# Sigmoid by exponential and reciprocal instead of exponential, logarithm, exponential, with context attention work placed ahead of the expert transposes

### What is the reference?

```
def _moe(h, w_router, b_router, w1, w3, w2):
    ...
    for e in range(N_EXPERTS):
        he = jax.nn.silu(h @ w1[e]) * (h @ w3[e])
        out = out + gates[:, e:e + 1] * (he @ w2[e])
    return out

def ab_layer(x, xc, mod, mod_c, w_in, w_out, ...):
    ...
    if update_ctx:
        oac = ctx_attention(qac, kac, vac).reshape(b, l, -1)
        obc = ctx_attention(qbc, kbc, vbc).reshape(b, l, -1)
        mixc = jnp.concatenate([oac, obc], axis=-1) * jax.nn.silu(gc)
        xc = xc + gate_c * (mixc @ w_out)
```

### Which lines change?

The second and third ScalarE step of every sigmoid are replaced by two VectorE operations (add 1, reciprocal), for the experts (128x256) and for the four context gates (128x512). All work of `CTX_WORK_TURNED` moves into `CTX_WORK`, ahead of the turn. The two context gates that ran at experts 10 and 11 run at 9 and 10, their weights `ab3_ctx` are loaded one expert earlier and into slot 7 instead of 0, and the slots of experts 9 to 15 and of `ab0` are dealt anew. The context half of the output projection waits for the mixed values of all its eight parts before its first product instead of before its fifth.

```
-        load_ab("ab0", 0, 512, 7)
+        load_ab("ab0", 0, 512, 6)
...
         EXPERT_SLOTS = [(5, 0, 3), (4, 1, 2), (6, 5, 0), (4, 1, 6), (0, 1, 2), (6, 0, 1), (2, 6, 0), (1, 7, 2), (6, 0, 1),
-                        (7, 2, 6), (1, 7, 2), (6, 1, 7), (2, 6, 0), (1, 7, 2), (6, 0, 1), (7, 2, 6)]
-        ctx_slot = {"ab1_ctx": 7, "ab2_ctx": 2, "uq_ctx": 7, "ab3_ctx": 0}
-        CTX_LOADS_BEHIND = {(1, 2): "ab1_ctx", (3, 1): "ab2_ctx", (3, 2): "uq_ctx", (9, 2): "ab3_ctx"}
+                        (2, 6, 0), (1, 2, 6), (0, 1, 2), (7, 6, 0), (1, 2, 6), (7, 0, 1), (2, 6, 7)]
+        ctx_slot = {"ab1_ctx": 7, "ab2_ctx": 2, "uq_ctx": 7, "ab3_ctx": 7}
+        CTX_LOADS_BEHIND = {(1, 2): "ab1_ctx", (3, 1): "ab2_ctx", (3, 2): "uq_ctx", (8, 2): "ab3_ctx"}
...
-        CTX_WORK = {1: [("pj0", 2)], 2: [("pj0", 3)], 3: [("pj1", 2), ("pj1", 3), ("cT", 2)], 4: [("heads", 2)],
-                    5: [("gT", 2)], 6: [("hT", 2)]}
-        CTX_WORK_TURNED = {3: [("cT", 3)], 5: [("gT", 3)]}
+        CTX_WORK = {1: [("pj0", 2)], 2: [("pj0", 3)], 3: [("pj1", 2), ("pj1", 3), ("cT", 2), ("cT", 3)], 4: [("heads", 2)],
+                    5: [("gT", 2), ("gT", 3)], 6: [("hT", 2)]}
...
-        CTX_FIRST, CTX_GATES_AT = 7, (10, 11)
+        CTX_FIRST, CTX_GATES_AT = 7, (9, 10)
         for e in range(CTX_FIRST, NE):
             g = e - CTX_FIRST
-            CTX_WORK[e] = ([("turns", g - 1)] * (g > 0) + [("scores", g)] * (g < 8)
+            CTX_WORK[e] = ([("turns", g - 1)] * (g > 0) + [("scores", g)] * (g < 8) + [("values", g - 1)] * (g > 0)
                            + [("gate", n) for n in range(2) if CTX_GATES_AT[n] == e])
-            CTX_WORK_TURNED[e] = [("values", g - 1)] * (g > 0)
...
                 turn_ff(ff_turned)
-                ctx_work(CTX_WORK_TURNED.get(e, []))
                 landed_expert(e, 2)
...
-                    if k == 4:
-                        pe.wait_ge(c_mixed, 10)
...
-            pe.wait_ge(c_mixed, 8)
+            pe.wait_ge(c_mixed, 10)
             for n in range(3):
                 out_rows(n)
...
-            def sigmoid(step, at):
-                act.activation(act1, up_b[:, 0:256], ACT.Exp, scale=-1.0).then_inc(step, 1)
-                act.wait_ge(step, at + 1)
-                act.activation(act1, act1, ACT.Ln, bias=ones[:, 0:1]).then_inc(step, 1)
-                act.wait_ge(step, at + 2)
-                return act.activation(act1, act1, ACT.Exp, scale=-1.0)
...
             def ctx_gate(n, dst):
                 ps = banks.wait(act, f"ga{n}")
-                link(act.activation(dst, ps[:, :], ACT.Exp, scale=-1.0))
-                link(act.activation(dst, dst, ACT.Ln, bias=ones[:, 0:1]))
-                act.activation(dst, dst, ACT.Exp, scale=-1.0).then_inc(ctx_gate_exped, 1)
+                act.activation(dst, ps[:, :], ACT.Exp, scale=-1.0).then_inc(ctx_gate_exped, 1)
...
                 act.wait_ge(up_done, e + 1)
-                sigmoid(sig_step, 2 * e).then_inc(silu_done, 1)
+                act.activation(act1, up_b[:, 0:256], ACT.Exp, scale=-1.0).then_inc(silu_done, 1)
...
             def gated(sem_, value, step, at):
                 dve.wait_ge(sem_, value)
+                dve.tensor_scalar(act1, act1, 1.0, None, ALU.add).then_inc(step, 1)
+                dve.wait_ge(step, at + 1)
+                dve.reciprocal(act1, act1).then_inc(step, 1)
+                dve.wait_ge(step, at + 2)
                 dve.tensor_tensor(act1, act1, up_b[:, 0:256], ALU.mult).then_inc(step, 1)
-                dve.wait_ge(step, at + 1)
+                dve.wait_ge(step, at + 3)
                 return dve.tensor_tensor(act2, act1, up_b[:, 256:512], ALU.mult)
...
             def ctx_gated(n, tmp):
                 ps = banks.wait(dve, f"ga{n}")
                 dve.wait_ge(ctx_gate_exped, n + 1)
+                link(dve.tensor_scalar(tmp, tmp, 1.0, None, ALU.add))
+                link(dve.reciprocal(tmp, tmp))
                 dve.tensor_tensor(tmp, ps[:, :], tmp, ALU.mult).then_inc(ga_copied, 1)
```

More of the change, by code:

```diff
@@ L507, in build @@
         c_ms, c_ready, c_copied = sem("c_ms"), sem("c_ready"), sem("c_copied")
-        up_gated, x_gated, sig_step, x_sig_step = sem("up_gated"), sem("x_gated"), sem("sigmoid_step"), sem("x_sigmoid_step")
+        up_gated, x_gated = sem("up_gated"), sem("x_gated")
         ctx_gate_exped, heads_squared = sem("ctx_gate_exped"), sem("heads_squared")
@@ L1802, in extras @@
                             act.wait_ge(x_up, n + 2)
-                            sigmoid(x_sig_step, n * 2).then_inc(x_silu, 1)
+                            act.activation(act1, up_b[:, 0:256], ACT.Exp, scale=-1.0).then_inc(x_silu, 1)
                             act.wait_ge(x_turned, n + 1)
@@ L1811, in extras @@
                         with act.Else():
-                            act.sem_inc(x_sig_step, 2)
                             act.sem_inc(x_silu, 1)
@@ L1816, in extras @@
                 with act.Else():
-                    act.sem_inc(x_sig_step, 2 * EXTRA)
                     act.sem_inc(x_silu, EXTRA)
@@ L2491, in extras @@
                             dve.wait_ge(x_up, n + 2)
-                            gated(x_silu, n + 1, x_gated, n).then_inc(x_ff, 1)
+                            gated(x_silu, n + 1, x_gated, n * 3).then_inc(x_ff, 1)
                             dve.wait_ge(x_down, n + 1)
@@ L2496, in extras @@
                         with dve.Else():
-                            dve.sem_inc(x_gated, 1)
+                            dve.sem_inc(x_gated, 3)
                             dve.sem_inc(x_ff, 1)
@@ L2500, in extras @@
                 with dve.Else():
-                    dve.sem_inc(x_gated, EXTRA)
+                    dve.sem_inc(x_gated, 3 * EXTRA)
                     dve.sem_inc(x_ff, EXTRA)
@@ L2511, in _ @@
                 dve.wait_ge(up_done, e + 1)
-                gated(silu_done, e + 1, up_gated, e).then_inc(ff_ready, 1)
+                gated(silu_done, e + 1, up_gated, 3 * e).then_inc(ff_ready, 1)
                 behind_ff(e)
```

### What did one profiled run look like?

One profiled execution on the slowest core, in us unless ns is written; L12 is line 12 of the kernel. 1 busy time (PEld: TensorE's weight loads), 2 busy tenths in 40 slices (PEclk: granted clock), 3 DMA queues, 4 the chain that ended last, 5 costly groups with the idle time before them and its releaser, 6 DMA issues.

```text
span 1022.9 us, 11884 instructions
## 1 busy us (share of the span) xinstructions
PE 947.8 (93%) x4348; PEld 507.7 (50%) x4349; DVE 373.6 (37%) x838; ACT 308.4 (30%) x700; POOL 31.6 (3%) x54
## 2 busy tenths in 40 slices
PE   3899989999998999987889879999989999999998
PEld 1455446546453345332345435445655456576763
DVE  1200497624271012421303220620666633346452
ACT  3211534232231212431313321311366632225320
POOL 0100200000000000000000000200000000000000
PEclk9999999999999999999989999999999999999999
DMA  9956473489680999997997999632425744332511
GB/s 349 362 201 218 70 286 131 163 298 329 206 312 19 391 393 356 372 396 260 334 340 264 388 395 279 222 129 72 145 103 167 240 129 165 118 130 85 140 24 42
DMA packets 105693, 230.75 MB, mean 226 GB/s; under 512 B 3124, under 2 KB 6504, under 8 KB 105496
## 3 DMA queue, kind: packets, MB, share of 16 engines
q1 hardware_dynamic: 100288, 217.85, 60.6%
q0 software_dynamic: 2208, 7.37, 2.6%
q10 hardware_dynamic: 3128, 4.62, 1.3%
HBM read 224.31 MB, written 5.51 MB: 225 GB/s over the span
## 4 chain that ended last, share of the span: by engine, by line
PE 79%; DMA 8%; DVE 5%; ACT 4%; issue 2%; SPq 1%; POOLq 1%; ACTq 0%; POOL 0%; DVEq 0%
PE bank L633 24%; PE bank L900 11%; PE bank L647 9%; PE bank L913 5%; PE bank L930 4%; PE bank L599 3%; PE bank L1137 3%; PE bank L1207 3%; DMA arena<-in_w_gate_e_dram 3%; PE bank L1226 2%; DMA arena<-in_gla_w_in_dram 2%; DMA arena<-in_w_up_e_dram 2%; PE bank L1217 2%; PE bank L829 1%; SPq L1353 1%
## 5 line engine op out<-in xcount | busy, mean ns | idle before, releaser
L633 PE MATMUL bank<-arena 128*128 128x512 f32 (+3 forms) x592 | 236.6, 557 | 1.9 <-DVE arena L2685 1.1
L633 PEld LDWEIGHTS bank<-arena 128*128 128x128 f32 x592 | 111.1, 190 | 118.0 <-issue 109.2
L900 PE MATMUL bank<-arena 128*64 128x512 f32 x512 | 117.7, 613 | 18.2 <-issue 18.2
L647 PE MATMUL bank<-arena 128*128 128x256 f32 (+1 forms) x384 | 99.4, 417 | 3.9 <-DMA arena<-in_gla_w_in_dram 2.4
L647 PEld LDWEIGHTS bank<-arena 128*128 128x128 f32 x384 | 72.0, 190 | 32.1 <-issue 21.5
L900 PEld LDWEIGHTS bank<-arena 128*64 128x64 f32 x512 | 40.8, 141 | 92.1 <-issue 91.5
L913 PE MATMUL bank<-arena,con 128*64 128x512 f32 x272 | 64.9, 620 | 4.1 <-ACT con L1835 3.4
L599 PE MATMUL bank<-arena,silu_c 128*32 128x512 f32 x384 | 49.4, 636 | 8.6 <-DMA arena<-in_w_mod_dram 5.5
L2355 DVE TENSOR_TENSOR con<-con,bank 128x256 f32<-128x256 f32 x17 | 7.2, 421 | 130.0 <-ACT con L1740 130.0
L1736 ACT ACTIVATE con<-bank 128x256 f32<-128x256 f32 x17 | 6.5, 383 | 156.2 <-PE bank L900 156.2
L913 PEld LDWEIGHTS bank<-arena,con 128*64 128x64 f32 x272 | 21.3, 143 | 37.2 <-issue 36.1
(11 more groups left out here) (409 smaller groups left out, 1204.3 us busy)
## 6 DMA issues: line engine op xcount, KB each, us to landing
arena<-in_w_gate_e_dram SPq DMA_DIRECT2D x16, 2048.0 KB, 13.9
arena<-in_w_up_e_dram SPq DMA_DIRECT2D x16, 2048.0 KB, 13.6
arena<-in_w_down_e_dram SPq DMA_DIRECT2D x16, 2048.0 KB, 13.4
arena<-in_w_mod_dram SPq DMA_DIRECT2D x12, 2048.0 KB, 11.7
arena<-in_mod_w_dram SPq DMA_DIRECT2D x12, 2048.0 KB, 8.2
arena<-in_ab_w_in_dram SPq DMA_DIRECT2D x7, 2048.0 KB, 12.9
arena<-in_gla_w_in_dram SPq DMA_DIRECT2D x6, 2048.0 KB, 10.8
arena<-in_cd_w_in_dram SPq DMA_DIRECT2D x6, 2048.0 KB, 7.9
```

The costliest lines, as they stand in the source:

```text
L633: mm = pe.matmul(ps[:, 0:n], lhs[:, k, tile * P:(tile + 1) * P], w[:, k, c0:c0 + n], start=(k == 0), stop=(k == kd_ - 1))
L647: mm = pe.matmul(ps[:, i * n:(i + 1) * n], w[:, k, c * P:(c + 1) * P], rhs[:, k, 0:n], start=(k == 0), stop=(k == KC - 1))
L900: mm = pe.matmul(up_b[64 * j:64 * j + 64, :], h[:, k, :], blocks[:, g + n:u + n + 1:u - g, :], start=(k == 0), stop=(k == KC - 1), tile_po ...
```

### What were the times without the change?

| | |
|---|---|
| median of 3 runs (lowest, highest) | 1023.24 us (1019.49, 1024.69) |
| the profiled execution, its own time | 1024.69 us |
| its span | 1022.9 us |
| TensorE matmul busy | 947.8 us (93%) |
| VectorE busy | 373.6 us (37%) |
| ScalarE busy | 308.4 us (30%) |
| first expert's up product to last expert's down product | 324.8 to 629 us |
| the three ScalarE steps of one sigmoid, 128x256 (lines 1736, 1738, 1740) | 0.38, 0.51, 0.42 us |

### What happened to the run time?

Change in run time: +1.5%.

| | before | after |
|---|---|---|
| median | 1023.97 us (4 runs) | 1037.99 us (4 runs, 1036.41 to 1040.3) |
| ratio, 95% interval | | 1.0147 [1.0108, 1.0185] |
| the profiled execution, its own time | 1024.69 us | 1038.54 us |
| its span | 1022.9 us | 1036.8 us |
| mean granted clock of TensorE | 0.990 | 0.979 |

The account below looks back on a forecast made before the run. TensorE was taken to bound the expert stage, idling for the silu chain and late weights. The terms 6.4 + 0.8 - 7.5 + 6.2 gave about +6 us, so 1029 us, range 1019 to 1038.

Parts of the forecast that it names:

- The price of the reciprocal: VectorE reciprocal in the sigmoid: 6.3 ns a column, carried on to 1.8 us for 256 columns and 3.4 us for 512.
- Up to expert 8: Expert stage: longer silu chain where context work doesn't cover it, and uncovered copies of the turned tile, together +6.4 us.
- Experts 8 to 15: From expert 9 on, before the last up product: earlier gates fill an idle wait, new slots cut queue gaps, -7.5 us.
- Expert 15: In the last expert: another +0.8 us, counted with the longer chain and the uncovered copy of the turned tile.
- The projection behind the experts: Behind the experts: the projection waits for the whole last gate's chain, which holds a 3.4 us reciprocal, +6.2 us.
- The strongest way to the other side: Reciprocal about 0.4 us at 256 columns, chain not growing, weights' gain staying: about 1017 us; chance of faster 0.13.

### Why was the prediction wrong?

The forecast was 1029 us with a range up to 1038, as a sum of +6 us; 14 us came. The direction held, and the waits were forecast well; the sum was too small by more than half, as it counted every wait at its own length and gave the products behind it the same duration as before.

The main cause of the outcome is the reciprocal on VectorE, in the path between two products of TensorE. It takes 1.75 us for 256 columns and 3.35 us for 512, where the two ScalarE steps that it replaced took 0.51 + 0.42 us for 256. With the new sigmoid alone in the kernel before, the time was 1038.62 us (ratio 1.0136), as slow as the whole change; with the old sigmoid back in the changed kernel it was 1027.88 (1.0024). A third to a half of what the change costs is no waiting but slower products: behind the lengthened waits TensorE's granted clock was lower. With TensorE kept busy by useless transposes in those waits, the changed kernel took 1026.13 us instead of 1037.99.

Step by step:

- **The price of the reciprocal: right.** Forecast from 1 and 32 columns were 1.8 and 3.4 us, measured 1.75 and 3.35. That is 6.2 ns a column ((3352 - 1754) / 256). The Trainium skill, "VectorE: DVE Perf Modes", section "First, the fixed hardware budget", says that the reciprocal is an iterative divide with a repeat count of 8. The trace agrees that it is slower for every element than a simple operation: the multiplication of the same shapes took 421 and 692 ns, 1.06 ns a column, so the reciprocal takes 5.9 times as long a column.
- **Up to expert 8, +6.4 us forecast, +11.5 measured in the profiled executions: the step that failed.** The forecast added the growth of each wait and nothing else. Of the 11.5 us, 5.0 are the turn and the down product of expert 7 (0.69 + 6.08 us instead of 0.44 + 3.65) and of the extra pass that expert 7 makes for further rows (0.69 + 5.76 instead of 0.44 + 3.65), at a granted clock of 0.81 and 0.83 where it was 1.00 before; TensorE had stood idle for 2.53 and 3.50 us just ahead of them, against 1.39 and 2.38. The other 6.5 are waits and match the forecast, though not one by one: in expert 0 the wait grew by 2.1 us and not 1.2, as the add stood behind another operation of VectorE. With the waits filled, the same down products took 3.65 us. The Trainium skill, "TensorE: Matmul & The Clock Gate", section "What's actually happening", puts it as "the default state is throttled, and activity releases the throttle"; the filled kernel agrees. How large this part comes out is in part chance: with only the four context gates' sigmoid put back, which alters nothing ahead of expert 8, the same stretch grew by 7.9 us and not by 11.5, and expert 7's down product took 3.65 us behind the same 2.53 us wait; with the old slots and gates it grew by 12.6.
- **Experts 8 to 15, -7.5 us forecast from fewer gaps in the weights, -6.8 measured: right in sign, and in size by luck in part.** 2.9 of the 6.8 us are clock: before, an up product behind a 5.73 us wait took 9.95 us; after, that wait was filled by gate work and the product took 7.07. Only 3.9 are from the weights and the order of work. One wait was not forecast: expert 9 now waits 2.43 us, because one of its two up weights is asked for at 498.38 us, when expert 8's up product ends, while before it was asked for ahead of that. With the old slots and gates put back, the kernel took 1046.97 us, so this part of the change does pay, 5 to 9 us.
- **Expert 15, +0.8 forecast, +0.9 measured: right in size.** Most of it is the new order of work and not the reciprocal: with the old sigmoid back in the changed kernel this stretch grew as well, by 1.2 us.
- **The projection behind the experts, +6.2 us forecast, +7.6 measured.** The wait was 6.12 us, as forecast; the first eight products then took 5.33 us instead of 3.70, which delayed what follows by 1.4 us, the same omission. Both edits are in that wait: with the new sigmoid alone it was 2.43 us, with the old sigmoid and the single wait 3.62. With the gates' sigmoid back on ScalarE it was 3.62 us and the kernel took 1032.82.
- **+1.45 us later were in no term.** The first attention scores, some 100 us behind the last changed instruction and behind the same 2.69 us wait as before, took 8.57 us instead of 7.11. With the old sigmoid back in the changed kernel they took 8.50 us as well, so it does not hang on the reciprocal.
- **The strongest way to the other side**, a reciprocal of 0.4 us whose 32-column time is start-up, did not come about.

Summed over the two spans, the changed kernel was 0.8 us ahead at the first expert, waits and work took 6.5 - 3.9 + 0.9 + 6.2 = 9.7 us more, and slower products 5.0 - 2.9 + 1.4 + 1.45, about 5 us. TensorE's busy time, 6.7 us more for the same 4348 matmuls, says about the same in another way. So does the clock of all runs: it was 0.981 on average over five executions of the changed kernel and 0.987 over 19 of the kernel before, and the span times the missing share, idle time at the lower clock included, is 19 and 13.5 us. Filling gained 12 us in the changed kernel and 4 in the kernel before (1021.81), but that difference of 8 is no better measure, since 4.8 of the 12 arose where nothing was filled. The clock's part of the 14 us is thus 5 to 7 us.

The other edits cancel. With the new sigmoid, the new order of work and the single wait, but the old slots and gates, the kernel took 1046.97 us; with the new sigmoid alone 1038.62; with everything 1037.99. So the order of work and the single wait cost 6 to 8 us, and the slots and gates give back 5 to 9.

What stays open: the single wait and the new order of work were not run apart from each other, the waits for weights were not filled, and why the same wait is followed by slow products in one execution and by fast ones in another was not found.

### What carries over to other kernels?

When work is moved between engines to free the less loaded one, cost the longest link of the chain that the bottleneck engine waits for: a float32 reciprocal on VectorE cost 6.2 ns a column, more than a logarithm and an exponential on ScalarE together at 256 columns. Look also at what else stands in the queue of the engine that gets the work. A wait of TensorE can cost more than its length; before adding 1 to 2 us of idle time to a loop, look at the granted clock and at the same product's duration ahead of and behind the existing waits. Where a wait can't be removed, useful work belongs in it first (the gate product before expert 10 did that). Useless transposes can help too: the changed kernel gained 1.1% with them. The kernel before was 0.35% faster with them, but not in the stretch where they stood (176.3 us instead of 176.6).

### What did the runs show of the hardware?

The clock behind a wait does not follow from that wait alone. The first attention scores (12 products, 96x512) come behind the same 2.69 us wait in all kernels; they took 7.11 us before, 8.57 after and 5.42 in the changed kernel with filled waits. The granted clock of that stretch, before, after and filled:

```profile
758.40:765.40 7.00, 6.91 (x12) 2.92 (x13) 3.48 (x8) 3.06 (x9) 0.00 (x0) 0.76 0.01 2
```

```profile
770.80:779.30 8.50, 8.42 (x13) 3.56 (x14) 3.53 (x8) 3.10 (x9) 0.00 (x0) 0.62 0.00 0
```

```profile
762.10:767.50 5.40, 5.34 (x13) 2.42 (x14) 3.60 (x8) 3.12 (x9) 0.00 (x0) 1.00 0.00 0
```

In the same way expert 7's down product, behind a 2.53 us wait, the turn and a wait of 0.56 us, took 6.08 us in the changed kernel and 3.65 both with the sigmoid alone and with the gates' sigmoid put back. So a single slow product is no proof of what a wait costs. The Trainium skill, "TensorE: Matmul & The Clock Gate", section "What's actually happening", says that the same kernel can show a different number of slow matmuls from run to run. The runs agree: over 19 executions of the kernel before, its mean granted clock went from 0.981 to 0.991.
